# Third mixer of a fused network: order of the convolution's taps, reversed keys, and the convolution turned and normed inside the attention

### Which function is being tuned?

```
u = h @ w_in                                        # 512 q, 128 k, 128 v, 512 + 512 for the gated unit
scores = q . k / sqrt(64) + bias[_t5_bucket(dist)]  # 8 query heads, 2 key heads, window of 128
attn   = softmax(concat(scores, sink))[..., :-1] . v
glu    = u[..., o3:o4] * sigmoid(u[..., o4:])       # 512 channels
c      = silu(layernorm(causal_depthwise_conv(glu, conv_w, conv_b), ln_g, ln_b))   # width 31
return concat([attn, c]) @ w_out
```

### Which lines change?

The taps are ordered by channel tile, all 31 of one before the next, and tap i waits for `tap_done` at i. They begin behind the first gated tile instead of the second, with 17 behind each of the first three; 112 stand ahead of the copies of the keys for 84 before, and ten inside the attention for 20. The keys and values are brought in reversed order by products with `flip`, so that the bias is read straight from memory into `bias_s`; its eight products and copies go. ScalarE takes all copies of the projection, VectorE copies the keys in two instructions for eight. TensorE turns the convolution ahead of the last pair's weighing, VectorE norms it ahead of the last two low parts, and TensorE turns it back between units 1 and 2 of the output projection. Gain and bias of the norm become scale and bias of ScalarE's silu, which works on four tiles of the turned convolution; the high part is then copied out of its result.

```diff
--- before.py
+++ after.py
@@ parameters, one column per tile of 128 channels where whole rows were @@
-          ("dgain", 640), ("sinks", 16), ("relb", 8), ("convw", 4 * KW), ("convb", 4), ("lng", 512), ("lnb", 512),
+          ("dgain", 640), ("sinks", 16), ("relb", 8), ("convw", 4 * KW), ("convb", 4), ("lng", 4), ("lnb", 4),
@@ pair_groups, turn_pe: the keys' group is turned against the flip matrix, its halves exchanged @@
-                    pieces += [(src(t), kk * T + t * P, rows, P) for t in range(NT)]
+                    pieces += [(src(t), kk * T + (1 - t if i in backward else t) * P, rows, P) for t in range(NT)]
...
-                    last = nc.tensor.transpose(bank[g % 4][0:rows, at:at + cols], src, ident)
+                    out = bank[g % 4][0:rows, at:at + cols]
+                    if name == "s1" and g == end - 1:
+                        last = nc.tensor.matmul(out, src, flip, start=True, stop=True)
+                    else:
+                        last = nc.tensor.transpose(out, src, ident)
@@ split_proj @@
-                if name != "a_out" and j >= TURNED_FROM.get(SPLIT_PROJ[name], 0):
-                    split_evac(eng, which, SPLIT_PROJ[name], j)
+                if j >= TURNED_FROM.get(SPLIT_PROJ[name], 0):
+                    if evac is not None:
+                        evac(eng, j)
+                    elif name not in ("a_out", "s_out"):
+                        split_evac(eng, which, SPLIT_PROJ[name], j)
@@ attend_pe (attend_dve has the like: last(v) ahead of its last two heads_lo_dve) @@
+            if before_last is not None:
+                before_last()
             weigh_pe(pe, name, n - 1)
@@ the taps @@
-        conv_bank = [bank[(TURN_AT["cat_s"][0] + 2 + t) % 4] for t in range(NT)]
-        TAPS = [(j, 2 * pair + c) for pair in range(2) for j in range(KW) for c in range(2)]
+        conv_bank = [bank[4], bank[6]]
+        TAPS = [(c, j) for c in range(4) for j in range(KW)]
@@ s_mix_pe @@
-            pe.wait_ge(bucket_in, 32)
-            nc.tensor.matmul(bank[0][0:8, :], pc("relb")[0:32, :], onehot, start=True, stop=True).then_inc(spread_done, 1)
...
+                if c == 0:
+                    pe.wait_ge(bucket_in, 32)
+                    nc.tensor.matmul(bank[0][0:8, :], pc("relb")[0:32, :], onehot, start=True,
+                                     stop=True).then_inc(spread_done, 1)
...
-            pe.wait_ge(rows_in, 32)
             pe.wait_ge(wide_act, 4)
             pe.wait_ge(wide_dve, 4)
-            for h in range(S_HEADS):
-                ge(pe, bias_out, h - 3)
-                nc.tensor.matmul(bank[4 + h % 4][:, :], flip, rows_s[:, h, :], start=True,
-                                 stop=True).then_inc(bias_done, 1)
+            projected(pe, "s_in")
+            for t in range(NT):
+                mm = nc.tensor.matmul(bank[7][:, (1 - t) * P:(2 - t) * P], flip, uS[:, t, 640:768], start=True, stop=True)
+            mm.then_inc(v_turned, 1)
...
-            pe.wait_ge(cat_low, PAIR_AT["s"] + PAIRS["s"])
+                pe.wait_ge(masked_done, PAIR_AT["s"] + PAIRS["s"])
...
-            pe.wait_ge(conv_cat, 1)
-            turn_pe(pe, "cat_s")
-            split_proj_pe(pe, "s_out")
+            attend_pe(pe, "s", before_last=conv_turn)
+
+            def after(c, j):
+                if c == 0 and j == 1:
+                    pe.wait_ge(ln_done, 1)
+                    turn_pe(pe, "cat_s")
+
+            split_proj_pe(pe, "s_out", after)
@@ s_mix_act @@
-            act.wait_ge(spread_ready, 1)
-            act.dma_start(spread.ap(), spread_sb).then_inc(spread_out, 16)
-            act.wait_ge(spread_out, 16)
+            gate(0)
+            act.wait_ge(spread_ready, 1)
+            act.dma_start(spread.ap(), spread_sb).then_inc(spread_out, 16)
+            gate(1)
+            act.wait_ge(spread_out, 16)
+            for t in range(NT):
+                src = bass.AP(tensor=spread, offset=1 + P * t, ap=[[1, P], [SPAN, S_HEADS], [1, T]])
+                act.dma_start(bias_s[:, :, t * T:(t + 1) * T], src).then_inc(rows_in, 16)
+            gate(2)
+            gate(3)
+            for m in range(*PROJ_AT["s_in"]):
+                for t in range(NT):
+                    proj_copy_one(act, m, t, (uS[:, t, 0:512], uS[:, t, 512:768])[m - PROJ_AT["s_in"][0]], scalar=True)
+            act.wait_ge(v_turned, 1)
+            nc.scalar.activation(vS[:, :, :].rearrange("p a b -> p (a b)"), bank[7][:, 0:T], ACT.Copy).then_inc(v_out, 1)
...
-                act.wait_ge(ln_done, 1)
-                nc.scalar.activation(cat[:, :, 512:1024], cat[:, :, 512:1024], ACT.Silu).then_inc(conv_cat, 1)
+                for j in (2, 3):
+                    g = TURN_AT["cat_s"][0] + j - 2
+                    act.wait_ge(turned, g + 1)
+                    for kk in range(2):
+                        c = 2 * j - 4 + kk
+                        last = nc.scalar.activation(silu_s[:, c, :], bank[g % 4][:, kk * T:(kk + 1) * T], ACT.Silu,
+                                                    bias=pc("lnb")[:, c:c + 1], scale=pc("lng")[:, c:c + 1])
+                    last.then_inc(silu_done, 1)
+                for j in (2, 3):
+                    act.wait_ge(silu_done, j - 1)
+                    nc.scalar.activation(hT_hi[:, 2 * j:2 * j + 2, :], silu_s[:, 2 * j - 4:2 * j - 2, :],
+                                         ACT.Copy).then_inc(turn_hi, 1)
@@ s_mix_dve @@
-                        v.wait_ge(tap_done, i - 1)
-                        tap = nc.vector.scalar_tensor_tensor(conv_s[c], g, convw[:, c, j:j + 1], conv_s[c],
-                                                             ALU.mult, ALU.add)
+                        v.wait_ge(tap_done, i)
+                        tap = nc.vector.scalar_tensor_tensor(acc, g, w, acc, ALU.mult, ALU.add)
...
             gated(0)
+            v.wait_ge(spread_done, 1)
+            v.wait_ge(bucket_in, 32)
+            nc.vector.scalar_tensor_tensor(spread_sb, bank[0][0:8, :], HD ** 0.5, off_mask, ALU.mult,
+                                           ALU.add).then_inc(spread_ready, 1)
+            taps(0, 17)
             gated(1)
-            taps(0, 28)
+            taps(17, 34)
             gated(2)
+            taps(34, 51)
             gated(3)
-            taps(28, 84)
-            proj_copy(v, "s_in", 1, lambda c: (uS[:, 1, 0:512], uS[:, 1, 512:768])[c])
+            taps(51, 112)
...
-            taps(84, 104)
+            taps(112, 114)
             turn_evac(v, 1, "s1")
-            attend_dve(v, "s", lambda i: taps(104 + 5 * i, 109 + 5 * i))
+            v.wait_ge(rows_in, 32)
+            attend_dve(v, "s", lambda i: taps(114 + 5 * i, 119 + 5 * i) if i < 2 else None, norm_conv)
+            split_proj(v, 1, "s_out", evac=conv_low)
...
-            step(v, nc.vector.tensor_tensor(ct, ct, pc("lng").unsqueeze(1).to_broadcast([P, NT, 512]), ALU.mult))
-            nc.vector.tensor_tensor(ct, ct, pc("lnb").unsqueeze(1).to_broadcast([P, NT, 512]), ALU.add)\
-                .then_inc(ln_done, 1)
+            last.then_inc(ln_done, 1)
+
+        def conv_low(v, j):
+            g = TURN_AT["cat_s"][0] + j - 2
+            v.wait_ge(turn_hi, TURN_DONE[g][1])
+            nc.vector.tensor_tensor(cat_lo[:, 2 * j:2 * j + 2, :], silu_s[:, 2 * j - 4:2 * j - 2, :],
+                                    hT_hi[:, 2 * j:2 * j + 2, :].bitcast(F32), ALU.subtract).then_inc(turn_lo, 1)
```

More of the change, by code:

```diff
@@ L198, in build @@
         ln_done = sem("ln_done")
-        conv_cat = sem("conv_cat")
         rec_done = sem("rec_done")
@@ L259, in cat_groups, with pair_groups @@
             return groups
-        def pair_groups(blocks):
+        def pair_groups(blocks, backward=()):
             groups = []
@@ L319, in build @@
                                 + [(lambda t, b=b: dkkS[:, t, 2 * b:2 * b + 2, :].rearrange("p a b -> p (a b)"), P,
-                                    qkS[:, 4 + b, :]) for b in range(2)])
+                                    qkS[:, 4 + b, :]) for b in range(2)], backward=(4,))
         gate_r = region(0, (KD, T))
@@ L614, in split_proj_pe, with split_proj @@
                         after(m - first, j)
-        def split_proj(eng, which, name, dst=None, midway=None, after=None, among=None):
+        def split_proj(eng, which, name, dst=None, midway=None, after=None, among=None, evac=None):
             first, end = PROJ_AT[name]
@@ L823, in weigh_pe, with attend_pe @@
             mm.then_inc(heads_done, 1)
-        def attend_pe(pe, name, between=None):
+        def attend_pe(pe, name, between=None, before_last=None):
             n = PAIRS[name]
@@ L929, in heads_lo_dve, with attend_dve @@
                                     ALU.subtract).then_inc(cat_low, 1)
-        def attend_dve(v, name, between=None, first=None):
+        def attend_dve(v, name, between=None, last=None, first=None):
             n = PAIRS[name]
@@ L944, in attend_dve @@
                     between(i)
+            if last is not None:
+                last(v)
```

(59 more changed lines are left out.)

39 lines of the change are left out of this document (18 added, 21 removed).

### What did one profiled run look like?

One profiled execution on the slowest core, in us unless ns is written; L12 is line 12 of the kernel. 1 busy time (PEld: TensorE's weight loads), 2 busy tenths in 40 slices (PEclk: granted clock), 3 DMA queues, 4 the chain that ended last, 5 costly groups with the idle time before them and its releaser, 6 DMA issues.

```text
span 1754.4 us, 26648 instructions
## 1 busy us (share of the span) xinstructions
PE 1476.6 (84%) x10836; PEld 1211.9 (69%) x10836; DVE 868.0 (49%) x1576; ACT 594.5 (34%) x970; POOL 22.7 (1%) x39
## 2 busy tenths in 40 slices
PE   7895756678867666599998879999899999889997
PEld 6764433356644333399996458999899988679997
DVE  5663211157632111555555966555655555565555
ACT  5451100034511000344431344444443433444442
POOL 0000000000000000000000000000000000000000
PEclk9997988889969889799999889999999998999999
DMA  9626999993259999955563324545455552445520
GB/s 403 246 96 232 427 428 428 429 428 119 97 222 426 428 427 429 404 192 184 183 231 112 130 89 152 190 182 180 168 192 192 191 192 96 150 183 183 182 83 25
DMA packets 31023, 409.22 MB, mean 233 GB/s; under 512 B 3376, under 2 KB 5424, under 8 KB 6368
## 3 DMA queue, kind: packets, MB, share of 16 engines
q1 hardware_dynamic: 28496, 404.85, 58.4%
q10 hardware_dynamic: 2448, 3.24, 0.6%
HBM read 407.02 MB, written 1.06 MB: 233 GB/s over the span
## 4 chain that ended last, share of the span: by engine, by line
PE 60%; DMA 15%; issue 13%; DVE 9%; ACT 2%; POOL 0%; SPq 0%; DVEq 0%; ACTq 0%; POOLq 0%
DMA ring<-stream 15%; PE bank L1506 7%; PE bank L1507 7%; PE bank L1510 7%; PE bank L1538 7%; PE bank L603 5%; PE bank L1779 3%; PE bank L1544 3%; PE bank L1321 3%; PE bank L1303 3%; PE bank L609 3%; DVE cat L1723 2%; PE bank L583 2%; PE bank L376 2%; PE bank L1638 2%
## 5 line engine op out<-in xcount | busy, mean ns | idle before, releaser
L475 DVE TENSOR_TENSOR unit_lo<-ring,unit_hi 128x1024 fp32r<-128x1024 f32 x324 | 394.9, 1225 | 329.8 <-ACT unit_hi L470 329.5
L470 ACT ACTIVATE unit_hi<-ring 128x1024 fp32r<-128x1024 f32 x324 | 341.5, 1060 | 459.8 <-PE bank L1510 285.1
L1506 PE MATMUL bank<-hT_hi,unit_hi 128*128 128x256 f32 x1408 | 342.3, 281 | 0.2
L1507 PE MATMUL bank<-norm_lo,unit_hi 128*128 128x256 f32 x1408 | 341.2, 280 | 0.0
L1506 PEld LDWEIGHTS bank<-hT_hi,unit_hi 128*128 128x128 f32 x1408 | 265.9, 189 | 4.1 <-DVE norm_lo L414 1.0
L1507 PEld LDWEIGHTS bank<-norm_lo,unit_hi 128*128 128x128 f32 x1408 | 265.4, 189 | 3.1
L1510 PE MATMUL bank<-hT_hi,unit_lo 128*128 128x256 f32 x1408 | 194.2, 279 | 0.0
L1303 PE MATMUL bank<-ring,work 128*32 128x256 f32 x1920 | 128.5, 421 | 61.6 <-DMA ring<-stream 50.5
L1510 PEld LDWEIGHTS bank<-hT_hi,unit_lo 128*128 128x128 f32 x1408 | 178.1, 188 | 0.0
L1303 PEld LDWEIGHTS bank<-ring,work 128*32 128x32 f32 x1920 | 65.2, 119 | 121.0 <-DMA ring<-stream 66.6
L1538 PE MATMUL bank<-unit_hi,act_hi 128*128 128x512 f32 x336 | 132.5, 394 | 0.0
(11 more groups left out here) (247 smaller groups left out, 1785.5 us busy)
## 6 DMA issues: line engine op xcount, KB each, us to landing
ring<-stream SPq DMA_DIRECT2D x185, 2048.0 KB, 12.9
work<-ahead SPq DMA_DIRECT2D x4, 2048.0 KB, 10.0
ahead<-ahead SPq DMA_DIRECT2D x2, 2048.0 KB, 7.7
work<-spread ACTq DMA_DIRECT2D x2, 1024.0 KB, 6.9
par<-params SPq DMA_DIRECT2D x1, 1455.5 KB, 17.4
x<-x_in SPq DMA_DIRECT2D x1, 1024.0 KB, 5.0
work<-final_rows ACTq DMA_DIRECT2D x2, 512.0 KB, 8.3
out<-x SPq DMA_DIRECT2D x2, 512.0 KB, 2.7
```

What stands on the lines that cost most here:

```text
L470: nc.scalar.activation(high_buf(name, u), raw_unit(name, u), ACT.Copy).then_inc(hi_done, 1)
L475: low = nc.vector.tensor_tensor(low_buf(name, u), raw_unit(name, u), high_buf(name, u).bitcast(F32), ALU.subtract)
L1506: nc.tensor.matmul(out, high[:, k, :], hT_hi[:, k, :], start=(k == 0), stop=False)
L1507: nc.tensor.matmul(out, high[:, k, :], norm_lo[:, k, :], start=False, stop=False)
```

### How fast was the old version?

| | us |
|---|---|
| median of 3 runs | 1757.36 (1755.82 to 1762.61) |
| profiled execution | 1756.2 |
| its span in the trace | 1754.4 |
| gated tiles of the mixer | from 932.8 to 961.7 |
| q, k, v projected | to 982.1 |
| first scores | 995.14 |
| statistics of the convolution | 1022.27 |
| output projection | from 1032.35 |

### Faster or slower?

New time over old: 1.0016, so close to no change.

The changed kernel takes 1760.03 us (median of 20 runs, 1758.13 to 1764.35) against 1757.26 for the one before. The ratio is 1.0016, with a 95% interval of 1.0009 to 1.0023: slower by 2.8 us, real but within 0.5%. (One of the 20 runs of the kernel before took 5988.5 us; the medians and the ratio hardly feel it.) The profiled execution took 1760.74 us with a span of 1758.8, 4.4 us over the span of before. The forecast was +7.

What follows compares the result with a forecast made beforehand. VectorE's convolution taps were taken to bound the changed stage. +9.1 to the scores, -0.9 in the attention and -1.1 behind it gave +7.1 us: 1763.3 from 1756.2, stated as 1764; range 1761 to 1767 (60%), wider 1757 to 1770.

Steps and rivals of the forecast that it cites:

- rival 3: Output projection and clock give more: scores at upper clock at once (-0.9), milestone 2.8 early, attention -1.5: +4, 1760; chance 14%.
- The taps: Convolution taps on VectorE: each waiting tap costs 0.514 us, 0.118 more than before; 57.5 us up to the key copies.
- Rival 1: Waiting costs nothing: taps stay at 0.396 us and scores come 4.1 us earlier; in all -7.2, 1749; chance 8%.
- The first tile: First gated tile on VectorE: some 0.9 us earlier, at 940.5, as the spread product moves behind the tile's products.
- Keys to scores: From keys ready at 999.7, turns and key products at TensorE's lower clock: scores start at 1004.2 against 995.14, +9.1.
- Attention: From first scores to the convolution's turn: VectorE relieved by 3.0 us, most not arriving; -0.9, bounds 0 and -2.
- Tail: Convolution's norm and output projection: TensorE idles 3.3 us before unit 2; -1.1 at the second half, bounds -2.8 and +1.3.
- What would show it: Signs expected in the changed trace, among them 20.8 us for 22.0 from the norm's start to the projection's second half.
- Rival 2: Norm and output projection give nothing, TensorE never at the upper clock until unit 2 is done: +9.5, 1765.7; chance 18%.
- the milestone: Start of the output projection's second half, 1044.27 before; the change was said to be worth what this moves.
- Edits at nothing: Edits priced at no time: bias rows fetched 12 us later, parameter load smaller by 1016 columns, zeroing in idle time.
- the same work follows in both kernels: Claim that behind the output projection's second half, 1044.27, nothing differs between the kernels; no time given to it.

Runs made afterwards that it cites:

- e2: The kernel before with one edit, every tap waiting for the one right in front: 1769.56 us, ratio 1.0063.
- e1: The changed kernel with an unused buffer of 1016 columns behind the constants, bringing the work buffer back to its old address: 1763.69 us, ratio 1.0034.

### Why was the prediction right, and where it was not?

1760.03 lies within 1757 to 1770, but below the 1761 to 1767 that the forecast gave itself, and at rival 3's number. The sign and its cause, the dependent taps, were right. That the total came so near is partly luck: errors in both directions met in it, as follows.

**The taps: right.** Forecast 0.514 us from start to start, measured 0.520; the key copies were to follow the first tap by 57.5 us and did by 58.1. The Trainium skill (VectorE: DVE Perf Modes, "The DRAIN you can't avoid") found eight copies no slower with a semaphore behind each and says that it "costs nothing extra here"; for these taps that fails by 0.125 us an instruction: e2 added nothing but the nearer wait and lost 11.8 us. The Trainium skill's remark in the same section, that a next operation which is not held starts earlier, agrees with the 0.396 us of taps that last 0.479. Rival 1 falls with it.

**The first tile: mis-sized.** It was forecast 0.9 us earlier and came 1.9 later (943.33 for 941.39). Of these 2.8 us, the norm ahead of the stage gave 0.6 (its mark at 926.97 for 926.42), and the other 2.3 are the clock: the tile's 32 passes took 9.21 us for 6.9. TensorE's granted clock is the third number from the end of each line (1.00 is the upper level, 2.4 GHz; 0.50 the lower, 1.2 GHz). The same stretches before:

```profile
923.50:931.00 7.50, 2.65 (x13) 2.65 (x14) 3.25 (x7) 3.14 (x5) 0.69 (x1) 0.57 0.04 11
931.00:935.00 4.00, 2.98 (x13) 1.79 (x12) 2.73 (x6) 0.84 (x2) 0.00 (x0) 0.94 0.02 4
```

And after:

```profile
923.50:931.00 7.50, 2.09 (x10) 2.09 (x11) 3.25 (x7) 3.13 (x5) 0.70 (x1) 0.77 0.04 11
931.00:935.00 4.00, 2.98 (x11) 2.35 (x10) 2.76 (x6) 2.12 (x3) 0.00 (x0) 0.50 0.02 4
```

From 935 to 939 it reads 1.00 before and 0.65 after. Before, the upper level was back near 931, 5 us behind the norm's mark on GpSimd, after near 938, 11 us behind it. That isn't the change's doing: in e1 it was 6 us and in the other changed versions 10 to 11, but in the kernel before with 96 bytes moved it was 5, and with 32 or 64 bytes moved, or with every tap waiting, 13 to 14. The forecast was measured from a profile that had it early, and so is the +9.7 above: the old mixer lasted 131.3 to 135.8 us in four profiles, the changed one 141.1 and, in e1, 139.4.

**Keys to scores: right.** Evacuation, turns at the lower clock (1.97) and key products (1.63 for 1.7). Scores came at 1007.28, 12.1 later than 995.14: 9.1 forecast, 0.6 from ahead of the stage, 2.3 from the clock at the first tile, 0.1 the rest.

**Attention: right in sign, a little more than said.** From first scores to the statistics 27.13 us before, 25.16 after: -2.0 for -0.9, at the lower bound. The first scores ran faster (1.3 us to the first maximum for 2.1), which rival 3 had as 0.9.

**Tail: right, but counted wrongly into the sum.** The prediction has the norm at 1021.4, the 0.9 us of the attention already in it, and the second half at 1043.2: 21.8 us for 22.0. Measured are 22.1, with a stop of 3.66 us on unit_hi (3.3 forecast) and unit 2 at the lower clock (3.55 for the eight, 3.57 forecast), which is the end that the forecast took. But its -1.1 is 1043.2 against 1044.27 and so holds the -0.9; the sum adds that -0.9 again. From its own terms it is +9.1 - 1.1 = +8.0, and the 20.8 us under "What would show it" should be 21.8. Rival 2 falls: unit 1's eight products took 1.86 us, the upper clock. Rival 3's number came without its tail of -2.8.

With the sum set right, the milestone was forecast at +8.0 and came at +10.3: 0.6 from ahead of the stage, 2.3 from the clock at the first tile, 0.1 between the keys and the scores, -1.1 from the attention, +0.3 from the tail.

**"Edits at nothing": the step that failed.** The bias rows were issued at 950.9 and nothing waited for them. The smaller parameter block was priced as a load and found hidden. As a load it was. As an address it gave back 3.2 to 3.7 us, against the sentence that after the milestone "the same work follows in both kernels": -0.07 us a tile where I had written nothing. With the old addresses the measured +6.0 has an interval of 3.7 to 8.3, which holds both the +7.1 as stated and the +8.0 as it should be. So the mixer's sum held within that interval, and the total, 4 us high as stated and 5 with the sum set right, was high mostly for a term that no step had.

### What carries over to other kernels?

Read how far apart equal instructions start, with and without a wait between them; where the second waited for the first, these taps paid their whole duration and a gap (0.52 us for 0.40). A long chain of short accumulations should alternate between independent accumulators, here always at least two, with a single one only where the engine would stand anyway. When terms of a forecast are added up, see that each is measured from where the one in front of it ends: a milestone taken against the old clock already holds what came earlier. An edit that changes the size of any buffer moves all behind it. Compare a stage that the edit doesn't touch before crediting it with the time, or hold the addresses with a spacer.

### What did the runs show of the hardware that I had not expected?

Moving one buffer by 32 to 96 bytes changed the rate of rows of back-to-back float32r products, most of them 128x256, by up to 1.8% (tiles of 8.347, 8.413, 8.445 and 8.500 us), the same in every feed-forward stage of a profile and in every profile of an address.

At the same place of nearly the same program, behind a stop of 5.7 us, TensorE's upper clock came back 5 or 6 us after the norm's mark in three profiles, 10 to 11 in five and 13 to 14 in three.
